# Start of the prompt pass reordered in group 0, and tile 0 of the convolution closed two steps earlier in every group

**Trace summary.** One profiled execution on the slowest core, in us unless ns is written; L12 is line 12 of the kernel. 1 busy time (PEld: TensorE's weight loads), 2 busy tenths in 40 slices (PEclk: granted clock), 3 DMA queues, 4 the chain that ended last, 5 costly groups with the idle time before them and its releaser, 6 DMA issues.

```text
span 2777.7 us, 67565 instructions; the slowest of 8 cores (2755.6 to 2777.7 us)
## 1 busy us (share of the span) xinstructions
PE 2309.3 (83%) x28766; PEld 1530.6 (55%) x28766; DVE 1385.5 (50%) x2446; ACT 1071.1 (39%) x2107; POOL 443.8 (16%) x478
## 2 busy tenths in 40 slices
PE   3889997666888669899876679998899987667999
PEld 2656653466255457466446635566656545663566
DVE  4655257455445865634664545315553474454531
ACT  2364144355331034632544542214552344453321
POOL 1100012311214520000331121100000033112100
PEclk7989998889699989899987968999999988896999
DMA  9729215900286383560663025817364167102721
GB/s 187 114 40 134 50 25 99 142 4 4 47 122 106 112 159 49 77 106 1 107 97 59 4 48 73 111 43 148 47 105 80 16 106 108 34 4 47 107 34 42
DMA packets 172231, 208.28 MB, mean 75 GB/s; under 512 B 12028, under 2 KB 137212, under 8 KB 171011
## 3 DMA queue, kind: packets, MB, share of 16 engines
q0 software_dynamic: 151312, 170.40, 40.3%
q1 hardware_dynamic: 20627, 33.55, 4.1%
HBM read 353.08 MB, written 16.58 MB: 133 GB/s over the span
## 4 chain that ended last, share of the span: by engine, by line
PE 67%; DVE 10%; issue 8%; DMA 7%; ACT 6%; SPq 1%; POOL 1%; DVEq 0%; ACTq 0%; POOLq 0%
PE pp L571 14%; PE pp L587 14%; PE pp L782 9%; PE pp L455 4%; PE pp L426 4%; DMA ring<-w_in 3%; PE pp L1042 3%; PE pp L689 2%; PE pp L726 2%; DMA AR<-swkv 2%; PE pp L524 2%; PE pp L711 2%; PE pp L362 1%; PE pp L697 1%; PE pp L1122 1%
## 5 line engine op out<-in xcount | busy, mean ns | idle before, releaser
L571 PE MATMUL pp<-AR,ring 128*128 128x320 bf16 (+2 forms) x3072 | 463.4, 314 | 16.4 <-DMA ring<-w_in 15.6
L587 PE MATMUL pp<-AR 128*128 128x384 bf16 (+2 forms) x3072 | 471.4, 313 | 0.0
L782 PE MATMUL pp<-AR 64*64 64x64 bf16 x13200 | 316.4, 205 | 161.5 <-issue 113.9
L571 PEld LDWEIGHTS pp<-AR,ring 128*128 128x128 bf16 x3072 | 302.7, 99 | 176.3 <-issue 23.8
L782 PEld LDWEIGHTS pp<-AR 64*64 64x64 bf16 x13200 | 292.1, 121 | 179.5 <-issue 177.5
L587 PEld LDWEIGHTS pp<-AR 128*128 128x128 bf16 x3072 | 301.0, 98 | 155.5
L1836 DVE TENSOR_TENSOR AR<-pp,AR 128x384 bf16<-128x384 f32 (+2 forms) x384 | 199.6, 522 | 260.6 <-ACT AR L1310 260.0
L1166 ACT ACTIVATE sq<-hT 128x384 bf16<-128x384 f32 (+2 forms) x240 | 111.4, 490 | 527.6 <-DVE hT L1842 430.3
L1310 ACT ACTIVATE AR<-pp 128x384 f32<-128x384 f32 (+2 forms) x384 | 177.4, 462 | 299.4 <-PE pp L571 266.7
L2077 DVE TENSOR_TENSOR AR<-pp,AR 128x512 bf16<-128x512 f32 x165 | 111.3, 690 | 176.8 <-PE pp L782 173.8
L1842 DVE TENSOR_TENSOR hT<-pp,hT 128x384 f32<-128x384 f32 (+2 forms) x96 | 49.9, 520 | 288.7 <-PE pp L587 288.4
(11 more groups left out here) (288 smaller groups left out, 3499.8 us busy)
## 6 DMA issues: line engine op xcount, KB each, us to landing
AR<-w_out POOLq DMA_DIRECT2D x48, 1024.0 KB, 18.4
ring<-w_in POOLq DMA_DIRECT2D x48, 1024.0 KB, 11.5
ring<-w_pw POOLq DMA_DIRECT2D x24, 512.0 KB, 8.4
ring<-w_k POOLq DMA_DIRECT2D x12, 1024.0 KB, 9.3
ring<-w_r POOLq DMA_DIRECT2D x12, 1024.0 KB, 11.7
ring<-w_v POOLq DMA_DIRECT2D x12, 1024.0 KB, 9.2
AR<-xp SPq DMA_DIRECT2D x15, 512.0 KB, 7.0
y_p<-AR SPq DMA_DIRECT2D x15, 512.0 KB, 10.5
```

What stands on the lines that cost most here:

```text
L571: m = e.matmul(ps[b][:, 0:n], wt[:, k, fi * 128:(fi + 1) * 128], hnb[:, k, c0:c0 + n], k == 0, k == 7)
L587: m = e.matmul(ps[b][:, 0:n], wo[:, f, o * 128:(o + 1) * 128], hid[t][:, f, 0:n], f == 0, f == 31)
L782: m = e.matmul(ps[bank][q, j * 64:(j + 1) * 64], l[q, j, :], r[q, j, :], pi == 0, pi == len(pairs) - 1)
```

**Starting point.**

- time before, median: 2778.29 us
- profiled execution, its own time: 2779.26 us
- span of its slowest core (core 5): 2777.7 us
- spans of the 8 cores: 2755.6 to 2777.7 us
- mean granted TensorE clock of the cores: 0.894 to 0.901
- busy: TensorE, its weight loads: 2309.3 us (83%), 1530.6 us (55%)
- busy: VectorE, ScalarE, GpSimd: 1385.5 us (50%), 1071.1 us (39%), 443.8 us (16%)
- chain that ended last: TensorE 67%, VectorE 10%, issue 8%, DMA 7%, ScalarE 6%

**Reference program.**

```python
def _conformer_conv(h, buf, w_pw1, b_pw1, w_dw, b_dw, ln_g, ln_b, w_pw2, b_pw2):
    u = h @ w_pw1 + b_pw1
    u = u[..., :D_MODEL] * sigmoid(u[..., D_MODEL:])
    full = concatenate([buf, u], axis=1)            # buf: 30 state rows (zeros for a prompt)
    c = conv1d(full, w_dw, groups=D_MODEL) + b_dw   # 31 taps, one filter for each channel
    mu = mean(c, -1); var = mean((c - mu)**2, -1)
    cn = (c - mu) * rsqrt(var + LN_EPS) * ln_g + ln_b
    return silu(cn) @ w_pw2 + b_pw2, full[:, -CONV_BUF:]

# layer 0: h += conv(rmsnorm(h));  h += sqrelu_mlp(rmsnorm(h))
# layer 1: h += rwkv7(rmsnorm(h)), with low-rank pairs w1 w2, a1 a2, g1 g2;  h += sqrelu_mlp(rmsnorm(h))
```

**Patch.** In group 0, the queue of SyncE brings the filters' constants (`cD`) and the state rows right behind the inputs, and the low-rank weights last; GpSimd loads the second and third weight pieces only once inputs and state rows have landed. TensorE transposes the state rows in step 2 of the convolution. VectorE works out the state's share of the taps one block at a time, and scales the low-rank weights in steps 4 to 11, one block in each; before, it did the scaling ahead of the norm and the taps of all blocks in step 1. In every group the last four steps are (6,0), (7,0), (6,1), (7,1), so that the sums of tile 0 are whole two steps ahead of the end; buffers go by the step's parity. The statistics of the tiles are split from their root, four outputs of the second product are accumulated together, one input block at a time, and half of the evictions of `back` in tile 1 move to VectorE. The norm of the MLP is placed later. The diff, cut:

```diff
+SEQ = [(j, t) for j in range(6) for t in range(2)] + [(6, 0), (7, 0), (6, 1), (7, 1)]
+POS = {jt: s for s, jt in enumerate(SEQ)}
+def hb(g, t, k):
+    return ("cld.c_hb" if t == 1 and k % 2 else "c_hb", g, t, k)
+def place_ago(s):
+    j, t = SEQ[s]
+    return POS[(j - 1, t)]
...
-            if g == 0:
-                for i in range(4):
-                    nr = 128 if i < 3 else 96
-                    w.wait_ge(*at("srow%d" % i))
-                    for h in range(2):
-                        b = 2 * (i % 3) + h
-                        if i < 3:
-                            w.wait_ge(*at("x_evA" if h == 0 else "x_evD", g, 3 + i))
-                        else:
-                            w.wait_ge(*at("acm.s_evA" if h == 0 else "dvm.s_evD", i - 3))
-                        for q in range(4):
-                            k = 4 * h + q
-                            m = e.transpose(out=ps[b][:, q * 128:q * 128 + nr], in_=srow[0:nr, i, k * 128:(k + 1) * 128], identity=identf[0:nr, 0:nr])
-                        m.then_inc(*sig("pem.s_tr", i, h))
+        def sample_rows():
+            for i in range(4):
+                nr = 128 if i < 3 else 96
+                w.wait_ge(*at("srow%d" % i))
+                for h in range(2):
+                    b = 2 + 2 * (i % 2) + h
+                    if i >= 2:
+                        w.wait_ge(*at("acm.s_evA" if h == 0 else "dvm.s_evD", i - 2))
+                    for q in range(4):
+                        k = 4 * h + q
+                        m = e.transpose(out=ps[b][:, q * 128:q * 128 + nr], in_=srow[0:nr, i, k * 128:(k + 1) * 128], identity=identf[0:nr, 0:nr])
+                    m.then_inc(*sig("pem.s_tr", i, h))
...
-                if s == 17:
-                    taps(15, 0, 1)
-                    lsum(14)
-                    taps(15, 1, 2)
-                elif s >= 2 and s < 17:
+                if g == 0 and s == 2:
+                    sample_rows()
+                if s >= 2 and s < 18:
                     taps(s - 2)
-                if s >= 3 and s != 17:
+                if s >= 3 and s < 18:
                     lsum(s - 3)
-            for t in range(2):
+            def bank_free(i):
+                if i < 2:
+                    w.wait_ge(*at("c_glu", g, 15))
+                elif i < 4:
+                    w.wait_ge(*at("cae.c_ev", g, 15))
+                else:
+                    w.wait_ge(*at("p2_res", g, i - 4))
+            def first_four(t):
                 c0, n = TT[t]
-                back(t, 7 if t else 0)
-                for o in range(8):
+                pn = NPC * g + 4
+                w.wait_ge(*at(ringk(pn), pn))
+                wt = ringv(pn)
+                for k in range(8):
+                    if k < 7 and t == 0:
+                        back(0, k + 1)
+                        if k == 0:
+                            lsum(15)
+                    elif 1 <= k < 5:
+                        back(1, 3 + k)
+                    if k == 0:
+                        for o in range(4):
+                            bank_free(t * 8 + o)
+                    w.wait_ge(*at(*hb(g, t, k)))
+                    for o in range(4):
+                        m = e.matmul(ps[o][:, 0:n], wt[:, k, o * 128:(o + 1) * 128], hnb[:, k, c0:c0 + n], k == 0, k == 7)
+                        if k == 7:
+                            m.then_inc(*sig("p2_mm", g, t * 8 + o))
+            def last_four(t):
+                c0, n = TT[t]
+                pn = NPC * g + 5
+                w.wait_ge(*at(ringk(pn), pn))
+                wt = ringv(pn)
+                for o in range(4, 8):
                     i = t * 8 + o
-                    b = i % 4
-                    pn = NPC * g + 4 + o // 4
-                    w.wait_ge(*at(ringk(pn), pn))
-                    if i < 2:
-                        w.wait_ge(*at("c_glu", g, 15))
-                    elif i < 4:
-                        w.wait_ge(*at("cae.c_ev", g, 15))
-                    else:
-                        w.wait_ge(*at("p2_res", g, i - 4))
-                    wt = ringv(pn)
+                    bank_free(i)
                     for k in range(8):
-                        if o == 0:
-                            if t == 0 and k < 7:
-                                back(0, k + 1)
-                            w.wait_ge(*at("c_hb", g, t, k))
-                        m = e.matmul(ps[b][:, 0:n], wt[:, k, (o % 4) * 128:(o % 4) * 128 + 128], hnb[:, k, c0:c0 + n], k == 0, k == 7)
+                        m = e.matmul(ps[i % 4][:, 0:n], wt[:, k, (o - 4) * 128:(o - 3) * 128], hnb[:, k, c0:c0 + n], k == 0, k == 7)
                     m.then_inc(*sig("p2_mm", g, i))
                     if t == 0:
-                        if o >= 1:
-                            back(1, o - 1)
-                    elif o < 4:
-                        nrm(1, g, 0, 2 * o, TT[0][1])
-                        nrm(1, g, 0, 2 * o + 1, TT[0][1])
-                    else:
-                        nrm(1, g, 1, o - 4, n)
-            for k in (4, 5, 6, 7):
+                        back(1, o - 4)
+                    elif o < 6:
+                        for k in range(4 * o - 16, 4 * o - 12):
+                            nrm(1, g, 0, k, TT[0][1])
+            back(0, 0)
+            first_four(0)
+            last_four(0)
+            first_four(1)
+            last_four(1)
+            for k in range(8):
                 nrm(1, g, 1, k, TT[1][1])
...
+            for s in range(17):
+                if s < 16:
+                    gate(s)
+                    if s == 15:
+                        table(SET_LE)
+                if s >= 1:
+                    x_ev(s - 1)
+                if g == 0 and s == 2:
+                    sample_rows()
+                if s >= 2:
+                    evict(s - 2)
             stats(0)
+            rstd(0)
             table(SET_SI)
             for k in range(9):
                 if k < 8:
                     silu(0, k)
                 if k >= 1:
                     h_ev(0, k - 1)
+                if k == 1:
+                    evict(15)
+                if k == 4:
+                    stats(1)
             table(SET_LE)
-            stats(1)
+            rstd(1)
             table(SET_SI)
             for k in range(9):
                 if k < 8:
                     silu(1, k)
-                if k >= 1:
+                if k >= 1 and k % 2 == 1:
                     h_ev(1, k - 1)
...
+            def h_ev(t, k):
+                c0, n = TT[t]
+                w.wait_ge(*at("c_bk", g, t, k))
+                w.on(e.tensor_copy(out=phases(hnb[:, k, c0:c0 + n]), in_=two_q(ps[4 + k % 2][:, 0:n]))).then_inc(*sig("cld.c_hb", g, t, k))
...
+            for s in range(18):
+                if s < 16:
+                    glu(s)
+                    j, t = SEQ[s]
+                if s < 13 and t == 0:
+                    halo(j)
+                elif s == 14:
+                    halo(7)
+                if g == 0 and s == 2:
+                    sample_rows()
+                    sample_col(0)
+                if s >= 3:
+                    csum(s - 3)
+                if s < 14:
+                    diag(s // 2, s % 2)
+                elif s == 14:
+                    diag(7, 0)
+                    diag(7, 1)
+                if s >= 3 and SEQ[s - 2][1] == 1:
+                    tail(SEQ[s - 2][0])
+                if g == 0 and s == 3:
+                    sample_col(1)
+                if g == 0 and 4 <= s < 16 and t == 0:
+                    sample_col(j)
+                if g == 0 and 4 <= s < 12:
+                    setup_lora(s - 4)
             var(0)
             for k in range(8):
                 norm(0, k)
+                if k == 1:
+                    csum(15)
             var(1)
-            for k in range(12):
+            for k in range(11):
                 if k < 8:
                     norm(1, k)
                 if 3 <= k < 11:
                     res(0, k - 3)
+                if k in (5, 7):
+                    h_ev(1, k - 4)
+            h_ev(1, 5)
+            h_ev(1, 7)
             w.wait_ge(*at("p2_mm", g, 7))
             for o in range(8):
                 res(1, o)
-                if o >= 1:
-                    nrm_hn(1, g, 0, o - 1, *TT[0], R_NMLP)
-            nrm_hn(1, g, 0, 7, *TT[0], R_NMLP)
+                for k in ((), (), (), (), (), (0, 1), (2, 3, 4), (5, 6, 7))[o]:
+                    nrm_hn(1, g, 0, k, *TT[0], R_NMLP)
...
-            for i in range(3):
-                load(0, i)
-            e.dma_start(out=W2A2[0:64, :], in_=w2[:, :]).then_inc(*dsig("w2a2"))
-            e.dma_start(out=W2A2[64:128, :], in_=a2[:, :]).then_inc(*dsig("w2a2"))
-            e.dma_start(out=G2[:], in_=g2[:, :]).then_inc(*dsig("w2a2"))
...
+            w.wait_ge(*at("xrow4", 0))
+            load(0, 1)
+            w.wait_ge(*at("srow3"))
+            load(0, 2)
+            e.dma_start(out=W2A2[0:64, :], in_=w2[:, :]).then_inc(*dsig("w2a2"))
```

(118 more changed lines are left out.)

45 lines of the change are left out of this document (20 added, 25 removed).

**Forecast.** The prediction took the two changed places to be bound by waits, not by TensorE's work. It summed 30 us at the start and 21 us in three groups to 51 us, so 2727 us, 8 times in 10 between 2708 and 2746.

**After the run.** Slower: a run takes 0.92% more time than it did.

The changed kernel is slower: 2802.76 and 2804.10 us against 2778.29 us (median of three, 2776.57 us the lowest). The ratio is 1.0092, 95% interval 1.0063 to 1.0121, about 26 us. Two further executions of it (2909.68 and 2906.55 us), in which one die had a granted clock near 0.84, count in no comparison, nor do six such slow ones of the kernels told of here (2789.03 to 2959.61 us). The forecast was 2727 us.

The account below looks back on a forecast made before the run.

Parts of the forecast that it names:

- The start, forecast at 30 us: Start of group 0: first taps closed at 55 to 58 us instead of 86.8 us, a gain of about 30 us.
- The gap at the end of the steps, forecast at 4 us: End of the convolution: TensorE's 5.0 us wait for the first SiLU mostly closes, about 4 us.
- I count 7 us for each group, 21 us in all: From the convolution's end on: gap mostly closed, about 4 us, and four outputs per evicted block filling ScalarE-bound waits.
- The slower way that the forecast named (2790 us): Group 0's constants, state rows and weights land late, VectorE and TensorE stand still, MLP awaits weights; about 2790 us, slower 0.02.

**Why the prediction was wrong.**

The main cause of the slower time is a circle of waits that the change closes between TensorE's and VectorE's programs in the second product of the convolution. It adds 15.5 to 18.5 us to each of the three groups (the first is what the circle added to the kernel before, the second what opening it took from the changed one) and eats a gain of some 43 us made elsewhere (30 at the start, 13 in the steps). `back` is the small product that brings a block from phases back to columns; an output is one block of the second product.

- **The start, forecast at 30 us: right in size.** The forecast was that the product starts at about 33 us instead of 65.2 us, and that the first taps are closed at 55 to 58 us instead of 86.8 us, held up by constants and state rows. They started at 33.2 us and were closed at 59.1 us, 1 us later than forecast. The first diagonals did wait, but for a row of 2 KB (`w0r`) sent behind the state rows and not for the constants: 4.5 us on VectorE, which cost TensorE 5.2 us. With the start changed alone the kernel took 2745.07 and 2756.35 us, 0.9884 of the time before (0.9846 to 0.9923), about 32 us less; a third execution, four of its cores at a lower clock, took 2781.99 us, and its four other cores were 19 us faster than before. So the gain at the start is measured as 30 us, and how much of it reaches the end is known only to between 19 and 34 us.
- **The gap at the end of the steps, forecast at 4 us: right in size.** With tile 0's sums whole earlier, the convolution's steps up to the first `back` became 3.8 to 4.5 us shorter in each group, and the wait for the first SiLU fell from 5.0 to 2.6 us. With the start changed alone, the steps of groups 1 and 2 took as long as before, so there this gain is the new end's.
- **"I count 7 us for each group, 21 us in all": the step that failed.** Behind the first `back`, 3 of those 7 us were to come; instead the stage grew from 42.9 to 64.5 us, 64.6 us in three groups. The forecast took the second product for a stretch bound by ScalarE, in which more products for each block fill waits, and did not follow the order in which each program meets its waits. In the kernel before, TensorE ran the first four `back` products of tile 1 behind outputs 1 to 4 of tile 0, so that three outputs stood between a `back` and the output that in the end waits for it. The change put them behind outputs 4 to 7. From output 4 on, an output needs a PSUM bank that a residual addition frees. VectorE's program, unchanged in this, has that addition behind a norm of tile 1; the norm writes a buffer that a SiLU must have read, and that SiLU one that a `back` must have read: the very `back` that now stands behind the output just ahead. So each output waits for work behind its neighbour: 6.1 us a turn. Nor was ScalarE the limit there: in 15 us of these turns it was busy for 3.5 us, VectorE for 4.9 us and TensorE for 6.3 us.
- **That this is the cause is shown from both sides.** With only VectorE's residual additions of tile 0 moved (the first four behind the second norm of tile 1, ahead of the norms that wait, the others one behind each of norms 4 to 7), the stage fell from 64.5 to 46.0 us and the kernel to 0.9906 of before (0.9875 to 0.9937). In the kernel before, with tile 1's first four `back` products moved behind outputs 4 to 7 (and its last four ahead of tile 1), the stage rose from 42.9 to 58.4 us and the kernel took 2825.5 us (once), 42 us more. In the changed kernel with each of these four `back` products one place earlier, so with one output between a `back` and the output that waits for it, the stage took 49.9 us and the kernel 2761.06 us (once). The grouping of outputs, the later norm and the evictions on VectorE might have been blamed instead: the first of these three kernels had them all and was fast again, the second had none of them and was slow.
- **The clock makes the circle dearer.** In it TensorE's granted clock falls to 0.50 (1.2 GHz): eight products take 2.72 us and not 1.47 us. With one output between a `back` and the output that waits for it, the third output ran at 1.47 us again. The Trainium skill, "TensorE: Matmul & The Clock Gate", section "What's actually happening", says that a gate lets the engine run at 1.2 GHz when it has been idle and at 2.4 GHz when it has been busy; the 2.72 us and 1.47 us of the same eight products agree with that.
- **What the circle rests on.** The Trainium skill, "PSUM — Partial Sum Buffer", section "Engine vs sequencer instructions", says that VectorE's and ScalarE's queues are strictly first in, first out and that matrix products start in program order. The trace agrees: with the same data ready, residual additions ran at 6 us intervals behind the norms, and at once (four in 2.2 us) where the program had them ahead.
- **Even without the circle the end is no faster.** With it opened on VectorE's side, tile 0's outputs took 21.1 us (26.1 before), 5.0 us less. Not all of that is the grouping's: four `back` products of tile 1, of 0.33 to 0.48 us each, have moved from this stretch into tile 1's, 1.3 to 1.9 us by estimate, and the grouping was not tested alone. The rest gives back about 8 us: 1.5 us until the first product, where the last step's `lsum` (a sum for the LayerNorm, which waits for its eviction) now stands behind the second `back`; 2.9 us in the gap ahead of tile 1, whose group of four needs four free banks at once, the last freed by an addition behind the last norm, which needs the `back` behind output 7; 1.6 us in tile 1, where the moved `back` products now are; and 2.2 us ahead of the MLP, whose norm now stands at the very end. With the some 4 us of the steps the whole change of the end is worth about 1 us a group, not 7. That each of these belongs to the move named beside it is read from the order of the programs and was not tested one by one; in the kernel before with only its `back` products moved the gap was 4.8 us (0.4 before) and tile 1 took 13.6 us (11.8), so the grouping is not needed for either.
- **The slower way that the forecast named (2790 us) was another.** It had constants late and the MLP waiting for its weights. The constants, rows and weights held the start up by one wait of 5.2 us, and the wait for the MLP's weights was 16.0 us against 15.6 us before. About 2803 us came from a wait that it didn't list.

The sum, in means of the cores: -30.4 (start) - 12.7 (steps, three groups) + 64.6 (end stage, three groups) + 5.8 (all other stages, within the spread of single cores, some 10 us a stage) = 27.3 us; measured 2764.5 to 2791.8 us.

**What to carry to other kernels.**

When a change moves an instruction within one engine's fixed program, write down for it what must have run on each other engine before its result is used, and what stands ahead of that use in those programs; if that way leads to the instruction right behind the moved one, the two programs wait for each other in turns, and no engine is busy throughout. Leave as many outputs between such an instruction and the one that waits for it as the latency of that way needs (here three were enough, one nearly so, none cost 6.1 us a turn). A change of several parts is best priced stage by stage: here two parts gained 43 us and the time still rose by 26 us.

**What the runs showed of the hardware.**

In the execution with the changed start alone, two of eight cores ran most of the convolution of group 0 at a granted clock of 0.81 although TensorE was busy throughout; another core in the same execution had 1.00 in the same windows. The windows of core 0 and then of core 4 (length; busy TensorE, its weight loads, VectorE, ScalarE, GpSimd, each with its number of instructions; clock; DMA; GB/s):

```profile
80.00:100.00 20.00, 20.00 (x169) 14.70 (x167) 13.90 (x39) 5.67 (x14) 0.88 (x1) 0.81 0.35 53
100.00:120.00 20.00, 20.00 (x180) 15.07 (x180) 15.58 (x38) 6.40 (x15) 0.87 (x1) 0.81 0.04 4
```

```profile
80.00:100.00 20.00, 20.00 (x200) 14.90 (x200) 17.90 (x45) 7.54 (x18) 0.88 (x1) 1.00 0.36 53
100.00:120.00 20.00, 20.00 (x216) 15.91 (x216) 16.98 (x37) 7.30 (x17) 0.87 (x1) 1.00 0.74 157
```

The 0.81 is no mean of full and half clock here: core 0's clock record holds one value, 0.8125, from 50.8 to 160.0 us, where the records of the kernel before and of the changed one hold 0.5 and 1.0 alone. In 20 us core 0 got 169 and 180 products done where core 4 got 200 and 216, and it was 18.7 us longer in that stage than the same core before. The same value stands in the records of all four cores of that die and of none of the other: on cores 0 and 1 in stretches from 34 to 249 us of their spans, on cores 2 and 3 from 2549 us to 2765 and 2758 us, where these two took 27 and 29 us longer than before from the MLP of group 2 to the end. What sets it off is not shown here.
